# Expert tokens in a two-layer transformer trunk: rows of a DRAM table moved by slot, in place of selection matmuls

**Trace summary.** The page is one execution under the profiler, slowest core; times in us unless marked ns, Lnnn a source line. Parts: engine busy times, 40 slices in busy tenths (PEclk is TensorE's granted clock), DMA queues, the critical chain, the costliest instruction groups (busy, mean ns, idle before and its releaser), DMA issues.

```text
span 1601.5 us, 22240 instructions
## 1 busy us (share of the span) xinstructions
PE 1535.1 (96%) x8142; PEld 1311.9 (82%) x8143; DVE 1211.8 (76%) x1029; ACT 1000.8 (62%) x839; POOL 22.6 (1%) x30
## 2 busy tenths in 40 slices
PE   6999989999899979999999999999999999999995
PEld 6898789999787768888888888888888888887884
DVE  4579764544633578888889889889888888888886
ACT  3565533433355347777777777777777777776773
POOL 2000100000000000000000000000000000000000
PEclk9999999999999989999999999999999999999998
DMA  9533365564533239999999999999998998998991
GB/s 329 164 130 119 118 204 205 183 204 163 184 132 106 79 124 357 377 342 340 374 342 338 380 349 338 372 367 321 371 372 312 372 372 319 374 371 298 369 370 50
DMA packets 196386, 440.10 MB, mean 275 GB/s; under 512 B 7007, under 2 KB 29599, under 8 KB 196352
## 3 DMA queue, kind: packets, MB, share of 16 engines
q1 hardware_dynamic: 193904, 431.39, 75.2%
q0 software_dynamic: 2448, 8.23, 1.8%
HBM read 438.48 MB, written 1.11 MB: 274 GB/s over the span
## 4 chain that ended last, share of the span: by engine, by line
PE 81%; DVE 9%; issue 5%; ACT 3%; DMA 1%; DVEq 0%; ACTq 0%; SPq 0%
PE ps L1304 79%; DVE w_lo L779 3%; PE ps L1739 1%; ACT w_hi L496 1%; DVE arena L1235 1%; DMA raw<-in_even_w_in_dram 1%; ACT t_hi L719 1%; DVE stat L848 1%; DVE xn L856 1%; PE ps L1396 0%; DVE xn L863 0%; DVE xn L876 0%; ACT L719 0%; DVE t_lo L785 0%; DVE aT_lo L1098 0%
## 5 line engine op out<-in xcount | busy, mean ns | idle before, releaser
L779 DVE TENSOR_TENSOR w_lo<-raw,w_hi 128x2048 fp32r<-128x2048 f32 x408 | 925.4, 2288 | 191.3 <-ACT w_hi L496 191.3
L496 ACT ACTIVATE w_hi<-raw 128x2048 fp32r<-128x2048 f32 x408 | 781.1, 1917 | 213.1 <-PE ps L1304 207.5
L1304 PE MATMUL ps<-w_hi,t_hi 128*128 128x512 f32 x1096 | 436.1, 398 | 8.4 <-ACT arena L512 2.9
L1304 PE MATMUL ps<-w_hi,t_lo 128*128 128x512 f32 x1096 | 428.6, 391 | 0.0
L1304 PE MATMUL ps<-w_lo,t_hi 128*128 128x512 f32 x1096 | 428.0, 390 | 0.0
L1304 PEld LDWEIGHTS ps<-w_hi,t_hi 128*128 128x128 f32 x1096 | 206.8, 189 | 53.2 <-issue 5.1
L1304 PEld LDWEIGHTS ps<-w_hi,t_lo 128*128 128x128 f32 x1096 | 206.6, 188 | 44.4
L1304 PEld LDWEIGHTS ps<-w_lo,t_hi 128*128 128x128 f32 x1096 | 207.1, 189 | 40.5
L1304 PE MATMUL ps<-t_hi,w_hi 128*128 128x256 f32 x672 | 193.9, 289 | 6.6 <-DVE w_lo L986 3.1
L1304 PE MATMUL ps<-w_hi,aT_hi 128*128 128x512 f32 x496 | 193.8, 391 | 0.0
L1304 PE MATMUL ps<-w_hi,aT_lo 128*128 128x512 f32 x496 | 193.2, 389 | 0.0
(11 more groups left out here) (210 smaller groups left out, 964.8 us busy)
## 6 DMA issues: line engine op xcount, KB each, us to landing
raw<-in_moe_w_in_dram SPq DMA_DIRECT2D x224, 1024.0 KB, 7.1
raw<-in_moe_w_down_dram SPq DMA_DIRECT2D x112, 1024.0 KB, 7.3
raw<-in_ffn_w_in_dram SPq DMA_DIRECT2D x22, 1024.0 KB, 5.4
raw<-in_even_w_in_dram SPq DMA_DIRECT2D x17, 1024.0 KB, 10.8
raw<-in_odd_w_qkv_dram SPq DMA_DIRECT2D x12, 1024.0 KB, 5.1
raw<-in_ffn_w_down_dram SPq DMA_DIRECT2D x11, 1024.0 KB, 4.9
raw<-in_even_w_out_dram SPq DMA_DIRECT2D x6, 1024.0 KB, 5.1
raw<-in_odd_w_out_dram SPq DMA_DIRECT2D x4, 1024.0 KB, 4.8
```

The lines of the kernel that those rows point to most:

```text
L496: act.activation(w_hi[:, n % CUT, :], raw[:, n % RAW, :], ACT.Copy).then_inc(hi_done, 1)
L779: dve.tensor_tensor(w_lo[:, n % CUT, :], raw[:, n % RAW, :], w_hi[:, n % CUT, :].bitcast(F32), ALU.subtract).then_inc(lo_done, 1)
L1304: return pe.matmul(o, a, b, start=start, stop=True, skip_group_check=True)
```

**Starting point.**

| | before |
|---|---|
| time, median of 3 | 1603.1 us |
| time of the profiled execution | 1603.26 us |
| its span, granted TensorE clock | 1601.5 us, 0.986 |
| TensorE matmul busy | 1535.1 us (96%) |
| VectorE busy | 1211.8 us (76%) |
| ScalarE busy | 1000.8 us (62%) |
| GpSimd busy | 22.6 us (1%) |
| weight loads and others on SyncE's queue | 431.39 MB, 75.2% of the 16 DMA engines |
| GpSimd's queue | 8.23 MB, 1.8% |
| chain that ended last | PE 81%, DVE 9%, issue 5%, ACT 3%, DMA 1% |

**Computes.**

```python
def moe_swiglu(x, w_router, w_in, w_down):      # 8 experts of width 3584, two for each token
    logits = (x @ w_router).astype(jnp.float32)
    top_val, top_idx = lax.top_k(logits, MOE_TOPK)
    gates = jax.nn.softmax(top_val, axis=-1)
    combine = jnp.sum(jax.nn.one_hot(top_idx, N_EXPERTS, dtype=jnp.float32) * gates[..., None], axis=-2)

    def per_row(args):
        xr, cr = args
        g, u = jnp.split(jnp.einsum('sd,edf->sef', xr, w_in), 2, axis=-1)
        act = jax.nn.silu(g) * u * cr.astype(xr.dtype)[..., None]
        return jnp.einsum('sef,efd->sd', act, w_down)
...
for l in range(DEPTH):
    ...
    x = layer_norm(DEEPNORM_ALPHA * x + h, ln_mix_g[l], ln_mix_b[l])
    f = swiglu(x, ffn_w_in[e], ffn_w_down[e]) if l % 2 == 0 else moe_swiglu(x, moe_router[e], moe_w_in[e], moe_w_down[e])
    x = layer_norm(DEEPNORM_ALPHA * x + f, ln_ffn_g[l], ln_ffn_b[l])
```

**Change tried.** A DRAM table `rows_by_slot` of 17 blocks of 128 rows of 4 KB takes the place of the selection. GpSimd fills it with zeros once, in the first layer, by one DMA. After the routing it writes each token's row to the two slots of its experts with four indirect DMAs. Each run r takes its input from block r+1: SyncE loads 128 rows into `x_slot` and TensorE turns them with eight transposes. The first run of all is still gathered by matmuls. Its output, unweighted, is copied by ScalarE to `y_slot` and written by SyncE to block r, whose input has been read by then, in the order of the runs. After the last run, GpSimd fetches each token's two output rows with four indirect DMAs, and VectorE weights and adds them. The scatter matmuls, the transposed selection, the hi/lo cut of the outputs, `acc` and the turning of the routing table in each run are gone. The core of the diff:

```diff
-        acc = area(0, TT * D).rearrange("p (t c) -> p t c", t=TT)
-        Pm = area(2048, TT * P).rearrange("p (t j) -> p t j", t=TT)
-        y_hi = t_hi[:, 1024:2048]
-        y_lo = t_lo[:, 1024:2048]
-        PmT = t_hi[:, 2048:2048 + SEQ]
+        y_tok = area(0, 2 * TT * D).rearrange("p (k t c) -> p k t c", k=2, t=TT)
+        x_slot = area(4096, D)
+        y_slot = area(5120, D)
+        Pm = area(6144, TT * P).rearrange("p (t j) -> p t j", t=TT)
...
+        slots = nc.dram_tensor("rows_by_slot", [(RUNS + 1) * P, D], F32, kind="Internal").ap()
...
+            def all_experts(done_runs):
                 with rounds(sp, NE, {unit: 42}) as e:
+                    run = e + done_runs
                     up_block(e, 0)
                     up_block(e, FE)
-                    with rounds(sp, FE_STEPS - 1, {unit: 6}) as f:
-                        up_block(e, f * 512 + 512)
-                        up_block(e, f * 512 + 512 + FE)
-                        down_block(e, f * 4)
+                    with rounds(sp, FE_STEPS - 2, {unit: 6}) as f:
+                        step_blocks(e, f)
+                    sp.wait_ge(sent, 16 * 2 * TT)
+                    y_rows = slots[bass.ds(run * P, P), :]
+                    sp.wait_ge(y_sb, run * 2 + 2)
+                    sp.dma_start(y_rows, y_slot).then_inc(y_out, 16)
+                    x_rows = slots[bass.ds(run * P + P, P), :]
+                    sp.wait_ge(ga_ps, run * 2 + 2)
+                    sp.dma_start(x_slot, x_rows).then_inc(slot_in, 16)
+                    step_blocks(e, FE_STEPS - 2)
                     down_block(e, 4 * (FE_STEPS - 1))
-            all_experts()
-            sp.wait_ge(rt_dve, 5)
-            with sp.If(sp.value_load(runs[0:1, 0:1], min_val=NE, max_val=NE * ROUNDS) > NE):
-                all_experts()
+            def last_outputs(n):
+                sp.wait_ge(y_sb, 2 * n + 2)
+                sp.dma_start(slots[n * P:n * P + P, :], y_slot).then_inc(y_last, 16)
+            all_experts(0)
+            sp.wait_ge(rt_dve, 4)
+            with sp.If(sp.value_load(runs[0:1, 0:1], min_val=NE, max_val=RUNS) > NE):
+                all_experts(NE)
+                last_outputs(RUNS)
+            with sp.Else():
+                last_outputs(NE)
...
             pool.dma_start(F_o, bass.AP(table.tensor, table.offset + OH * 512, [[1, P], [512, OH], [1, SEQ]])).then_inc(F_in, 16)
             pool.memset(qz_o, 0.0).then_inc(set_up, 1)
+            pool.wait_ge(set_up, 5)
+            pool.dma_start(slots.rearrange("(r p) c -> p r c", p=P),
+                           qz_o[:, 0:4, :].rearrange("p h s -> p (h s)").rearrange("p (r c) -> p r c", r=1).to_broadcast([P, RUNS + 1, D])).then_inc(cleared, 16)
             pool.wait_ge(tr_hi, TR_BEFORE[3])
             pool.dma_start(gb[:, 0, :], everywhere(ln_mix_g[0], D)).then_inc(par_in, 16)
             pool.dma_start(gb[:, 1, :], everywhere(ln_mix_b[0], D)).then_inc(par_in, 16)
...
+            pool.wait_ge(cleared, 16)
+            pool.wait_ge(rows_sb, 2)
+            for k in range(2):
+                for t in range(TT):
+                    n = TT * k + t
+                    pool.indirect_dma_start(slots, bass.IndirectOffsetOnAxis(rows[:, 0, n:n + 1], 0), xn[:, t, :], None).then_inc(sent, 16)
+            pool.wait_ge(y_last, 16)
+            for t in range(TT):
+                for k in range(2):
+                    n = TT * k + t
+                    pool.indirect_dma_start(y_tok[:, k, t, :], None, slots, bass.IndirectOffsetOnAxis(rows[:, 1, n:n + 1], 0)).then_inc(y_back[t], 16)
...
-            def out_parts(ahead=2):
+            def outputs(ahead):
                 act.wait_ge(w_used, unit.at(ahead))
                 for b in range(2):
-                    act.activation(y_hi[:, 512 * b:512 * b + 512], ps[:, 4 + b, :], ACT.Copy, scale=cj[:, 0:1]).then_inc(yh, 1)
+                    act.activation(y_slot[:, 512 * b:512 * b + 512], ps[:, 4 + b, :], ACT.Copy).then_inc(y_sb, 1)
...
             def expert(last=False):
-                out_parts()
                 hi()
                 hi()
+                outputs(4)
                 silu()
                 hi()
                 hi()
                 act_turned()
-                with rounds(act, FE_STEPS - 1, {unit: 6, a_c: 1, t_c: 1}):
+                with rounds(act, FE_STEPS - 2, {unit: 6, a_c: 1, t_c: 1}):
                     hi()
                     hi()
                     silu()
                     for _ in range(4):
                         hi()
                     act_turned()
+                hi()
+                hi()
+                silu()
+                hi()
+                hi()
+                act.wait_ge(w_used, unit.at(2))
                 gathered()
+                hi()
+                hi()
+                act_turned()
                 if not last:
...
+            for k in range(2):
+                mine(dve.tensor_tensor(L(8 + k), L(2 + k), L(1), ALU.mult))
+            settle()
+            for k in range(2):
+                mine(dve.tensor_reduce(rank[:, k, :], L(8 + k), AX_X, ALU.max))
+            settle()
+            for k in range(2):
+                mine(dve.tensor_scalar(rank[:, 2 + k, :], rank[:, k, :], 1000.0 + P, float((NE - 1) * P), ALU.is_ge, ALU.mult))
+                mine(dve.scalar_tensor_tensor(out=rank[:, k, :], in0=l1[:, 2 + k, :], scalar=float(P), in1=rank[:, k, :], op0=ALU.mult, op1=ALU.add))
+            settle()
+            mine(dve.tensor_tensor(rank[:, 0:2, :], rank[:, 0:2, :], rank[:, 2:4, :], ALU.add))
+            settle()
+            for n in range(2):
+                dve.tensor_scalar(rows[:, n, :].rearrange("p (k t) -> p k t", k=2), rank[:, 0:2, :], P * n - 1000.0, None, ALU.add).then_inc(rows_sb, 1)
...
-            def out_parts():
-                dve.wait_ge(yh, y_c.up(2))
-                for b in range(2):
-                    dve.scalar_tensor_tensor(out=y_lo[:, 512 * b:512 * b + 512], in0=ps[:, 4 + b, :], scalar=cj[:, 0:1],
-                                             in1=y_hi[:, 512 * b:512 * b + 512].bitcast(F32), op0=ALU.mult, op1=ALU.subtract).then_inc(yl, 1)
-            def add_back():
-                for t in range(TT):
-                    for half in range(2):
-                        dve.wait_ge(sc_ps, sc_c.up())
-                        a = acc[:, t, 512 * half:512 * half + 512]
-                        dve.tensor_tensor(a, a, ps[:, SC_BANKS[2 * t + half], :], ALU.add).then_inc(sc_add, 1)
...
             gathered()
             def expert(last=False):
-                out_parts()
                 lo()
                 lo()
-                add_back()
-                if last:
-                    dve.wait_ge(sc_add, sc_c.at())
-                    for t in range(TT):
-                        mine(dve.scalar_tensor_tensor(out=acc[:, t, :], in0=xn[:, t, :], scalar=ALPHA, in1=acc[:, t, :],
-                                                      op0=ALU.mult, op1=ALU.add))
                 lo()
                 gate(1)
                 lo()
                 act_lo(ps[:, 2, :])
-                dve.wait_ge(pmT_ps, mt_c.up())
-                dve.tensor_copy(PmT, ps[:, 3, 0:SEQ]).then_inc(pmT_sb, 1)
-                dve.tensor_copy(cj[:, :], ps[:, 3, SEQ:SEQ + 1]).then_inc(pmT_sb, 1)
-                turn_round()
-                select()
-                with rounds(dve, FE_STEPS - 1, {unit: 6, s_c: 1, t_c: 1}):
+                if last:
+                    dve.wait_ge(sent, 16 * 2 * TT)
+                    for t in range(TT):
+                        mine(dve.tensor_scalar(xn[:, t, :], xn[:, t, :], ALPHA, None, ALU.mult))
+                with rounds(dve, FE_STEPS - 2, {unit: 6, s_c: 1, t_c: 1}):
                     for _ in range(4):
                         lo()
                     gate(2)
                     lo()
                     lo()
                     act_lo(ps[:, 2, :])
+                for _ in range(4):
+                    lo()
+                gate(2)
                 gathered()
+                lo()
+                lo()
+                act_lo(ps[:, 2, :])
                 if not last:
                     lo()
                     lo()
-            all_but_last = dve.value_load(runs[0:1, 1:2], min_val=NE - 1, max_val=NE * ROUNDS - 1)
-            with rounds(dve, all_but_last, {unit: 42, s_c: FE_STEPS, t_c: FE_STEPS, ga_c: 2, y_c: 2, sc_c: 4, mt_c: 1, own: 4}):
+            all_but_last = dve.value_load(runs[0:1, 1:2], min_val=NE - 1, max_val=RUNS - 1)
+            with rounds(dve, all_but_last, {unit: 42, s_c: FE_STEPS, t_c: FE_STEPS, ga_c: 2}):
                 expert()
             expert(last=True)
-            dve.wait_ge(pmT_sb, all_but_last * 2 + 2)
-            out_parts()
             def last_add(t, half):
                 cols = slice(512 * half, 512 * half + 512)
-                dve.wait_ge(sc_ps, sc_c.up())
```

(147 more changed lines are left out.)

**Predicted.** The prediction took TensorE to bound the experts, with DMA nearly full at 369 GB/s. From 1603.1 us, -33 (experts), +27 (first layer) and +9 (end) gave 1606 us, with a lower clock 1607 us; range 1590 to 1624 us.

**Effect.** Change in run time: +1.9%.

The changed kernel takes 1634.05 us (median of 4, 1629.57 to 1638.4), the kernel before 1603.42 us beside it: a ratio of 1.0188, with a 95% interval of 1.0155 to 1.0221. It is slower by 1.9%; 1607 us were forecast, with a range up to 1624 us.

A forecast was written before the change was run, and what follows sets the result against it.

The forecast's parts named there:

- -33 us in the experts: Eight experts: selection, scatter and small waits go, and an expert takes 120.4 us in place of 124.5, DMA included.
- +27 us in the first layer: First layer: the 8.9 MB zero fill, about 30 us beside weight loads, delays the first normalization's parameters while TensorE idles.
- +9 us at the end: After the last down product: a 1.3 us copy, 512 KB store, indirect fetches of 4 us each, four 0.75 us VectorE passes.
- +1 us: Whole kernel: a little for a lower clock after the longer pause, taking 1606 us to 1607 us.
- The row that the prediction took for the first addition (1588.08): End of the kernel: the first addition was said to start at 1588.08, 5.4 us after the last down product.
- by TensorE alone an expert would take about 119.2 us: Each expert: 7.0 us beyond seven 16.79 us steps go; transposes (under 1 us) and a 0.8 us wait stay.
- DMA as the bound: Experts: engines 99% busy at 369 GB/s; 45.1 MB take 122 us, or 119 at 380, giving back part of 42 us.

**Why the prediction was wrong.**

The prediction gave 1607 us (1590 to 1624), slower with a chance of 0.62, as a sum of -33 us in the experts, +27 us in the first layer, +9 us at the end and +1 us. The kernel took 1634.05 us (ratio 1.0188, 1.0155 to 1.0221). The direction and the two costs were right; the gain was not there. That the forecast lay only 4 us above the old time came from this gain alone.

**The first layer, +27 us: right.** The prediction said that the 8.9 MB zero fill of the DRAM table would hold back the parameters of the first normalization, which were issued behind it on the same queue. They landed 36.6 us after their issue in place of 9.8, and the normalization ran 26.9 us later. With the fill issued behind the parameters, and nothing else changed, the kernel took 1611.61 us (ratio 1.0035) and the parameters landed in 8.6 us. Of the 27 us, 24.5 came back by the medians.

**The end, +9 us: right.** It was 9.7 us longer: 28.5 in place of 18.8 us from the last down product. The store of the last outputs took 2.9 us from its issue to GpSimd's first fetch, the second fetch's rows came 5.1 us after its issue, and VectorE has four more passes of 0.75 us. The row that the prediction took for the first addition (1588.08) was that of the second half of the first 128 tokens; the first one stood at 1586.73. This moved the sum by no more than 1.4 us. The end is seen in the two traces; no run undid it.

**The experts, -33 us: wrong, and this is the main cause of the miss.** Eight experts took 998.2 us in place of 999.4. The failed step is "by TensorE alone an expert would take about 119.2 us": it took the 7.0 us beyond the seven steps for matmul time and small waits, and kept only 0.9 us of transposes and a 0.8 us wait. In the profiled execution of the changed kernel there are again 7.0 us, counted from its trace:

| beyond seven steps of 16.79 us, in each expert | forecast | measured |
|---|---|---|
| eight transposes of the next input (a step of 17.66 in place of 16.79) | under 1 | 0.87 |
| wait for the gated values ahead of the first turn (0.29 before) | 0.8 | 1.46 |
| pause ahead of the last down products | 0 | 2.77 |
| half clock at that pause | 0 | 1.5 |
| rest | 0 | 0.4 |

The 1.5 us come from the stretch between the last turn of an expert and the first turn of the next, less a step and the two pauses. In the changed kernel 22.80 - 16.79 - 2.77 - 1.46 = 1.8 us are left in one expert and, with 23.06 us, 2.0 us in the next; in the kernel with VectorE's order changed, where the clock stayed up, 21.17 - 16.79 - 2.50 - 1.46 = 0.4 us are left. The wait ahead of the first turn was 0.29 us before, when the scatter matmuls and the transposes of `Pm` stood ahead of it; no run put other work there, so that they covered it is argued and not shown.

The gather matmuls had run exactly where TensorE must wait for the turned values to be rounded by ScalarE and cut by VectorE. They hid that wait. In the kernel before, the cut was done 1.60 us before TensorE, busy with 3.74 us of gather matmuls, came to need it: only 1.60 us of these could go without a pause. With 12 of the 16 left out of the kernel before, 2.7 us of work in each expert, only 1.5 us were saved and a pause of 0.96 us opened (1591.92 us, ratio 0.9925). Conversely, with 2.84 us of matmuls that nobody reads put into the pause of the changed kernel, 22 us of work in all, it took 1625.09 us, 9 us less than without them.

The change also made the wait longer than it had been. It moved the two copies of the next input on ScalarE and the two subtractions on VectorE ahead of the cuts of the last down weights, and both engines work in order. With VectorE's subtractions put behind the cuts the pause was 2.50 us and the kernel took 1624.11 us. With ScalarE's copies behind them too, and the zero fill behind the parameters, the pause was 1.97 us and the kernel took 1597.31 us.

**The clock, +1 us: the costly place was missed.** The prediction expected a lower clock only behind the long pause of the first layer. There it was at half for 30.7 us in place of 6.8, but TensorE was busy for only 5.0 us of 31. It was also at half for 3.4 us, once for 6.8 us, at the pause of 2.77 us in each of the eight experts: 12 matmuls in 4 us in place of 19. The matmuls put into the pause kept the clock at 2.4 GHz through all eight, so the pause is what brought it about. The clock was at one of its two levels, 1.2 or 2.4 GHz, in every record of these runs. The Trainium skill, "TensorE: Matmul & The Clock Gate" (What's actually happening), says that there are only these two, and the trace agrees.

**DMA as the bound: wrong as well, though it made the forecast smaller.** The prediction took 369 to 380 GB/s for near the most that the engines give, from a busy share of 0.99 and the best slice of the page, and cut 42 us of gain to 33. The changed kernel moved 400 GB/s over 16 us of an expert, at a share of 1.04, and 415 GB/s during the fill, and no wait for a load shows among the longest waits of its experts. So a busy share of 0.99 at 369 GB/s was no limit, for 16 us at least. Whether loads could have kept up with experts of 119 us stays open, as no run had any: with VectorE's order changed an expert took 122.8 us, for which 45.1 MB are 367 GB/s. The Trainium skill, "DMA: Bandwidth & Descriptors" (Where 436 GB/s comes from), has about 358 GB/s of HBM bandwidth for a core as what binds transfers from HBM to SBUF, and 435 GB/s for the ports. Here, with one core at work, 400 GB/s, most of it reads from HBM, is over the first, so the measurement decides, and the 415 GB/s of the fill is under the second.

With both faults mended, the fill behind the parameters and VectorE's subtractions behind the cuts, the kernel took 1598.5 us, ratio 0.9974 (0.9963 to 0.9985). So the moves by slot were not slow in themselves, though they gained next to nothing: by the medians 24.5 us of the 31 were the place of the fill, and a further 10 to 13 us the order at the end of an expert, of which most was the clock in the profiled executions.

Open: why the half clock comes behind some pauses of 1.97 us (three of eight) and 2.50 us (one of eight in each of two runs) and not behind others, and how much of the rest of the wait could be covered. The times of the kernels with the 2.77 us pause also lie in two groups: 1629.57 and 1631.46 against 1636.64 and 1638.4 us, and with the fill moved 1602.85 to 1604.98 against 1611.61 to 1613.13 us. The shorter times have the higher mean clocks (0.971 against 0.963 to 0.966, and 0.976 to 0.979 against 0.973 to 0.974), as if fewer of their pauses brought the half clock. Both traces are of the longer groups, so this is not shown. Against the shorter groups the order at the end of an expert is worth 5 to 6 us in place of 10 to 13. If the 6 us between the profiled execution and the shorter pair lay in the experts, these gained 7 us there in place of 1, still far from 33.

**What to carry to other kernels.**

Before work is counted as a gain on the busiest engine, look at what the other engines do in that time: matmuls between a transpose and its consumer are free up to the length of the copies between them, and taking them out leaves a pause, and behind the pause perhaps a half clock. Read for every wait that follows the removed work when its releaser ended (in the kernel before at 950.05, for a need at 951.65, behind 3.74 us of matmuls) and what stands ahead of it in the in-order engines. A large transfer belongs behind the small urgent ones on a queue; ask of each new DMA which issues follow it and who needs these first.

**What the runs showed of the hardware.**

- A pause of TensorE of 2.76 to 2.77 us went with 3.4 or 6.8 us at 1.2 GHz, beginning between 0.8 us before and 1.4 us behind its end, in all eight experts of both traces that had it; pauses of 2.50 us in one of eight in each of two runs, of 1.96 to 1.97 us in three of eight, of 1.46 us and of 0.96 us in none. In the kernel before, the last expert alone has a pause of 2.02 us, and 3.4 us of half clock behind it.
- Small transfers behind an 8.9 MB one on GpSimd's queue landed after it (34.7 and 36.6 us), while loads on SyncE's queue ran beside it (a median of 5.8 us to landing for those of `in_ffn_w_in`).
- The DMA engines moved 415 GB/s while filling a DRAM table from SBUF beside some weight loads, and 400 GB/s in a 16 us stretch of weight loads.
- An indirect fetch of 128 rows of 4 KB occupied GpSimd for 0.94 to 0.97 us, with 0.30 us to the next.
